# Head-norm gains moved behind the transposes, and the bf16 copy of a convolution fused into its last tap, in the mixer stage of a hybrid decoder layer

## The diff under test

The gain of the head norm is no longer multiplied in on the 128x512 tile; it is a 128x1 column (two heads of 64 stand on the 128 partitions after the transpose), applied by the operation that copies the transposed tile out of PSUM. The last tap of the convolution writes the bf16 tile XCb directly; the same tap is computed a second time, for all four channel groups, into the f32 tile XC, and the separate cast is gone. The inputs `gqb`/`gkb` (128x512) become `gqp`/`gkp` (128x1).

```diff
             def headnorm(src_ps, bsrc, Gb, dst, bdst):
...
-                P.op(DVE, TT_(TK[:].rearrange("p (h d) -> p h d", h=8), src_ps.rearrange("p (h d) -> p h d", h=8),
-                              SK[:, 16:24].unsqueeze(2).to_broadcast([128, 8, 64]), ALU.mult), reads=[bsrc, bSK], writes=[bTK])
-                P.op(DVE, TT_(dst, TK[:], Gb[:], ALU.mult), reads=[bTK, bPBT], writes=[bdst])
+                P.op(DVE, TT_(dst.rearrange("p (h d) -> p h d", h=8), src_ps.rearrange("p (h d) -> p h d", h=8),
+                              SK[:, 16:24].unsqueeze(2).to_broadcast([128, 8, 64]), ALU.mult), reads=[bsrc, bSK], writes=[bdst])
...
-                    P.op(DVE, CP_(KTt[:, :, t * 128:(t + 1) * 128], PM0[:, :, t * 128:(t + 1) * 128]), reads=[bPM0], writes=[bKTt])
+                    P.op(DVE, TS_(KTt[:, :, t * 128:(t + 1) * 128], PM0[:, :, t * 128:(t + 1) * 128], GKP[:, 0:1], None, ALU.mult), reads=[bPM0, bPBT], writes=[bKTt])
...
-                        P.op(DVE, CP_(QTt[:, :, t * 128:(t + 1) * 128], PM0[:, :, t * 128:(t + 1) * 128]), reads=[bPM0], writes=[bQTt])
+                        P.op(DVE, TS_(QTt[:, :, t * 128:(t + 1) * 128], PM0[:, :, t * 128:(t + 1) * 128], GQP[:, 0:1], None, ALU.mult), reads=[bPM0, bPBT], writes=[bQTt])
...
-                    for j in range(1, 4):
+                    for j in range(1, 3):
                         P.op(DVE, STT_(XC[:, c, :], XR[:, c, j:j + 256], CW[:, c, j:j + 1], XC[:, c, :], ALU.mult, ALU.add),
                              reads=[bXR, bXC, bC0], writes=[bXC])
+                    P.op(DVE, STT_(XCb[:, c, :], XR[:, c, 3:259], CW[:, c, 3:4], XC[:, c, :], ALU.mult, ALU.add),
+                         reads=[bXR, bXC, bC0], writes=[bXCb])
+                for c in range(4):
+                    P.op(DVE, STT_(XC[:, c, :], XR[:, c, 3:259], CW[:, c, 3:4], XC[:, c, :], ALU.mult, ALU.add),
+                         reads=[bXR, bXC, bC0], writes=[bXC])
                 P.op(DVE, CP_(XR[:, :, 0:3], XR[:, :, 256:259]), reads=[bXR], writes=[bXR])
-                P.op(DVE, CP_(XCb[:], XC[:]), reads=[bXC], writes=[bXCb])
```

More of the change, by code:

```diff
@@ L363, in build @@
     w_in = din("w_in", [D, 2560])
-    gqb = din("gqb", [128, 512])
-    gkb = din("gkb", [128, 512])
+    gqp = din("gqp", [128, 1])
+    gkp = din("gkp", [128, 1])
     cw = din("cw", [128, 4, 4])
@@ L483, in build @@
             PBT = sb("PBT", [128, NOWN, 32]); bPBT = Buf()
-            GQB = sb("GQB", [128, 512]); GKB = sb("GKB", [128, 512])
+            GQP = sb("GQP", [128, 1]); GKP = sb("GKP", [128, 1])
             X = [sb("X%d" % i, [128, 2, D]) for i in range(2)]; bX = [Buf(), Buf()]
@@ L525, in build @@
             P.dma(SP, PBT[:], pastb, writes=[bPBT])
-            P.dma(SP, GQB[:], gqb, writes=[bPBT])
-            P.dma(SP, GKB[:], gkb, writes=[bPBT])
+            P.dma(SP, GQP[:], gqp, writes=[bPBT])
+            P.dma(SP, GKP[:], gkp, writes=[bPBT])
             P.op(DVE, lambda e: e.memset(XR[:, :, 0:3], 0.0), writes=[bXR])
@@ L580, in chain1 @@
                              reads=[bWIN, bHT], writes=[bPK[bk]])
-                    headnorm(PK[bk][:], bPK[bk], GKB, KN[:], bKN)
+                    headnorm(PK[bk][:], bPK[bk], None, KN[:], bKN)
                     for pr in range(4):
                         P.op(PE, TR_(PM0[:, pr, t * 128:(t + 1) * 128], KN[:, pr * 128:(pr + 1) * 128], IDB[:]), reads=[bKN], writes=[bPM0])
-                    P.op(DVE, CP_(KTt[:, :, t * 128:(t + 1) * 128], PM0[:, :, t * 128:(t + 1) * 128]), reads=[bPM0], writes=[bKTt])
+                    P.op(DVE, TS_(KTt[:, :, t * 128:(t + 1) * 128], PM0[:, :, t * 128:(t + 1) * 128], GKP[:, 0:1], None, ALU.mult), reads=[bPM0, bPBT], writes=[bKTt])
                     bv = pkc[0] % 2; pkc[0] += 1
@@ L599, in chain1 @@
                                  reads=[bWIN, bHT], writes=[bPK[bq]])
-                        headnorm(PK[bq][:], bPK[bq], GQB, KN[:], bKN)
+                        headnorm(PK[bq][:], bPK[bq], None, KN[:], bKN)
                         for pr in range(4):
                             P.op(PE, TR_(PM0[:, pr, t * 128:(t + 1) * 128], KN[:, pr * 128:(pr + 1) * 128], IDB[:]), reads=[bKN], writes=[bPM0])
-                        P.op(DVE, CP_(QTt[:, :, t * 128:(t + 1) * 128], PM0[:, :, t * 128:(t + 1) * 128]), reads=[bPM0], writes=[bQTt])
+                        P.op(DVE, TS_(QTt[:, :, t * 128:(t + 1) * 128], PM0[:, :, t * 128:(t + 1) * 128], GQP[:, 0:1], None, ALU.mult), reads=[bPM0, bPBT], writes=[bQTt])
                         for pr in range(4):
@@ L952, in make_in_maps @@
         "w_in": f(w_in[0]),
-        "gqb": f(np.broadcast_to(np.tile(np.asarray(q_norm_g[0], np.float32), 8), (128, 512))),
-        "gkb": f(np.broadcast_to(np.tile(np.asarray(k_norm_g[0], np.float32), 8), (128, 512))),
+        "gqp": f(np.tile(np.asarray(q_norm_g[0], np.float32), 2).reshape(128, 1)),
+        "gkp": f(np.tile(np.asarray(k_norm_g[0], np.float32), 2).reshape(128, 1)),
         "cw": f(np.asarray(lru_conv_w[0], np.float32).reshape(4, 4, 128).transpose(2, 1, 0)),
```

## The computation

```python
z = h @ w_in[l]
q, k, v, xr, gr = jnp.split(
    z, [ATTN_WIDTH, 2 * ATTN_WIDTH, 3 * ATTN_WIDTH, 3 * ATTN_WIDTH + LRU_WIDTH], axis=-1)
q = rmsnorm(q.reshape(B, S, ATTN_HEADS, HEAD_DIM), q_norm_g[l])
k = rmsnorm(k.reshape(B, S, ATTN_HEADS, HEAD_DIM), k_norm_g[l])
v = v.reshape(B, S, ATTN_HEADS, HEAD_DIM)
attn = moba_attention(q, k, v)
xr = causal_dwconv(xr, lru_conv_w[l], lru_conv_b[l])
lru = rg_lru(xr, lru_wa[l], lru_ba[l], lru_wx[l], lru_bx[l], lru_lambda[l]) * jax.nn.gelu(gr)
```

## The kernel as it stood

| what | value |
|---|---|
| time, median of 2 runs | 4873.99 us (4870.8 to 4877.18) |
| the profiled execution's own time | 4922.05 us |
| its span, slowest core (all 8: 4857.5 to 4920.5) | 4920.5 us |
| PE busy | 3820.6 us (78%) |
| ACT busy | 3320.3 us (67%) |
| DVE busy | 2096.7 us (43%) |
| POOL busy | 910.5 us (19%) |
| first and last XCb copy (start) | 282.8 and 1484.6 us |

### One profiled run, no edit

One profiled execution on the slowest core, in us unless ns is written; L12 is line 12 of the kernel. 1 busy time (PEld: TensorE's weight loads), 2 busy tenths in 40 slices (PEclk: granted clock), 3 DMA queues, 4 the chain that ended last, 5 costly groups with the idle time before them and its releaser, 6 DMA issues. The chain is left out here.

```text
span 4920.5 us, 104246 instructions; the slowest of 8 cores (4857.5 to 4920.5 us)
## 1 busy us (share of the span) xinstructions
PE 3820.6 (78%) x32525; PEld 2210.2 (45%) x32688; DVE 2096.7 (43%) x4720; ACT 3320.3 (67%) x6462; POOL 910.5 (19%) x2107
## 2 busy tenths in 40 slices
PE   2565555666654999999999999977888888887887
PEld 0232223333332555555555555544555555555555
DVE  0377778887882000101010000004565565566566
ACT  0066656565555999898998999972665665566565
POOL 0000001101010000000000000001443444444355
PEclk9787768878786999999789999987787988879979
DMA  6521111111104120212212010013001100100100
GB/s 175 199 78 52 52 50 45 51 41 55 42 27 82 26 52 22 55 32 49 50 29 39 7 31 7 8 51 96 25 25 35 38 25 29 44 25 29 44 23 19
DMA packets 189372, 228.90 MB, mean 47 GB/s; under 512 B 101696, under 2 KB 135360, under 8 KB 187488
## 3 DMA queue, kind: packets, MB, share of 16 engines
q1 hardware_dynamic: 170960, 168.59, 12.4%
q0 software_dynamic: 17872, 53.63, 3.5%
HBM read 168.57 MB, written 53.61 MB: 45 GB/s over the span
## 5 line engine op out<-in xcount | busy, mean ns | idle before, releaser
L310 ACT ACTIVATE PP<-SB 128x512 bf16<-128x512 f32 x3264 | 1631.9, 634 | 117.3 <-PE OB L338 109.2
L338 PE MATMUL SB<-QX,KX 96*128 96x256 bf16 (+1 forms) x6528 | 1298.2, 278 | 30.3 <-DMA QX<-NS_s 30.0
L338 PE MATMUL OB<-VX,PP 128*128 128x65 bf16 x13056 | 956.0, 194 | 93.0 <-DVE AO L317 34.6
L338 PEld LDWEIGHTS OB<-VX,PP 128*128 128x128 bf16 x13056 | 663.9, 97 | 789.1 <-issue 758.8
L338 PE MATMUL PU<-HTD,WUP 128*128 128x256 bf16 x5984 | 913.7, 300 | 123.9 <-ACT UB L310 105.9
L328 DVE SCALAR_TENSOR_TENSOR ACC<-UB,FCW,ACC 128x256 f32<-128x256 f32 x1408 | 697.9, 526 | 407.5 <-ACT ACC L310 266.0
L338 PEld LDWEIGHTS PU<-HTD,WUP 128*128 128x128 bf16 x5984 | 610.4, 106 | 317.9 <-issue 204.4
L770 DVE RECIPROCAL RD<-OB 128x1 f32<-128x1 f32 x272 | 45.7, 168 | 1427.0 <-PE OB L338 953.1
L338 PE MATMUL PK<-WIN,HT 128*128 128x512 bf16 x1234 | 420.1, 441 | 150.4 <-DVE HT L318 52.1
L310 ACT ACTIVATE ACC<-UB,FCB,FCW 128x256 f32<-128x256 f32 x704 | 402.6, 594 | 126.7 <-DVE ACC L328 65.3
L338 PEld LDWEIGHTS SB<-QX,KX 96*128 96x128 bf16 (+1 forms) x6528 | 431.4, 99 | 55.3 <-issue 30.8
(11 more groups left out here) (118 smaller groups left out, 3742.0 us busy)
## 6 DMA issues: line engine op xcount, KB each, us to landing
X<-xs SPq DMA_DIRECT2D x32, 1024.0 KB, 4.8
WAS<-w_ada SPq DMA_DIRECT2D x12, 2048.0 KB, 15.2
WSW<-w_up SPq DMA_DIRECT2D x88, 256.0 KB, 3.3
XT<-xs SPq DMA_DIRECT2D x17, 1024.0 KB, 4.8
out<-XT POOLq DMA_DIRECT2D x16, 1024.0 KB, 5.0
WIS<-w_in SPq DMA_DIRECT2D x8, 1280.0 KB, 14.8
AT_s<-AO POOLq DMA_DIRECT2D x136, 64.0 KB, 3.0
AT<-AT_s SPq DMA_DIRECT2D x34, 256.0 KB, 3.7
```

Source lines behind the costliest of these rows:

```text
L310: f = _w(lambda e: e.activation(out=out, in_=in_, func=func, **kw), _fs(out))
L338: return _w(lambda e: e.matmul(out, lhsT=lhsT, rhs=rhs, start=start, stop=stop), _fs(rhs))
```

## On the chip

The kernel now needs 1.1% less time.

The kernel after takes 4825.69 us (median of 27 runs, 4811.43 to 4907.93), the kernel before 4888.2 us over 26 runs of the same series (4868.89 to 4961.26). The ratio is 0.9893 with a 95% interval of 0.9861 to 0.9924: 1.07% faster, which is 52 us of the 4873.99 us that the forecast started from. The forecast was 26 us (4848 us, range 4805 to 4885 us), so the time lies in the range and the gain is twice the predicted one.

What follows compares the result with a forecast made beforehand. Stage 1 was taken as bounded by VectorE, fullest but not saturated, and by chains through PE and ACT. 4874 - 22 (work) - 5 (chains) gave about 4847 us; predicted 4848 us, range 4805 to 4885 us.

Steps and rivals of the forecast that it cites:

- What bounds the stage: Stage 1, about 1200 us: VectorE fullest but a fifth waiting on chains through PE and ACT; work and chain length count.
- VectorE's work, 22 us less, one for one: Stage 1: 67 us of gain multiplies and 22 of casts removed, 61 of taps and 6 of copies added; 22 less.
- a gain multiply: Head norm in stage 1: 0.685 us each, removed 64 times for keys and 34 for queries, 67 us.
- a repeated tap: Convolution in stage 1: four more taps a block, 128 x 0.476 us, 61 us added.
- the gain column in the PSUM copy: Head norm's copy out of PSUM: the scalar column adds 0.06 us to 0.421 us, 98 times, 6 us.
- The chains, "about 5 us beyond the 22": Stage 1: key and query tiles reach transposes 0.68 us sooner, gate matmuls skip the cast; partly hidden, about 5 us gained.
- Attention and the channel stage stay as they are: After stage 1: both keep their instructions, so the forecast takes no gain or loss from them.
- The way to come out slower: repeated taps ahead of work that others need, 61 us: Build-time order in stage 1: repeated taps cost 1.9 us in each of 32 blocks, removed work hidden; +61 us, 4935 us.

Runs made afterwards that it cites:

- a second other order: Kernel before, operations unchanged, with the scheduler adding 210 instead of 200 to the latency of a TensorE operation in stage 1; 4902.27 us, ratio 1.001.

## Review

### Why the time was in the range and the gain twice the forecast

**The main cause.** The change shortens the serial stretch of VectorE work between ScalarE's copy of the recurrent input (XR) and the gate matmuls that wait for the bf16 convolution. In the 17 blocks with queries ("own" blocks) this stretch went in the mean from 13.85 to 11.6 us on core 0, while the rest of the block kept its 31.2 to 31.4 us; in the median of the cores such a block went from 45.3 to 43.0 us, and each of the other blocks from 31.9 to 30.6 us. From the end of the first block to that of the last the kernel took 1149 instead of 1200 us, 51 of the 57.6 us by which stage 1 ended sooner; most of the other 7 us lies ahead of the first block's end, which varies by 16 to 21 us from core to core in either kernel. The end of stage 1 accounts for all of the measured gain (ratio 0.9893, 52 us of 4874). Built in two other orders, the same pair of kernels differed at the end of stage 1 by 36.0 and 42.8 us, with the stretch shorter by 1.5 and 1.6 us. About 45 us is what the change is worth, and some 12 of the 57.6 us are the good luck of one order against another.

**How far this is shown.** That shorter chains and not less work made most of the gain is shown by the convolution part (last tap into the bf16 tile, repeated taps, no cast), which adds 39 us of VectorE work: put on the kernel before it moved the end of stage 1 forward by 21.8 us, and put on the kernel with the new head norm by 30 us. That this one stretch carries the gain is inferred from where the time went. With the convolution part alone the stretch lost 2.4 us and the rest of an own block grew by 1.6 us; with the head-norm part alone the stretch lost 0.2 us and the rest 0.8 us. A microsecond off the stretch is thus not always a microsecond off the block, and no run changed the stretch and nothing else.

**What bounds the stage.** The forecast said that VectorE is the fullest engine of stage 1 but not saturated, and that both its work and the chains through the other engines count. The runs bear it out: 61 us less work with the new head norm alone moved the end of stage 1 forward by 27.6 us, and the convolution part did so with more work. After the change VectorE is busy 78 and 83% of two long stretches, against 76 and 81% before. (TensorE and ScalarE, which the forecast had busy 51 to 63% in its rows, are busy 56 to 63% there; nothing hung on it.)

**VectorE's work, 22 us less, one for one.** The size of the work was right (its busy time fell by 19 us), and so were the terms: a gain multiply 0.68 us, a repeated tap 0.48 us, the gain column in the PSUM copy 0.06 us (480 against 421 ns). What failed is its price. With 98 multiplies put back on VectorE whose results nobody reads, 67 us, stage 1 grew by 21.5 us only, 0.32 us for each microsecond. At that price the 19 to 22 us are worth 6 to 7 us. The price is rough, since it comes from one order and the orders of one kernel spread over 31 to 38 us. The convolution part alone adds 39 us of work, and that kernel was still faster, 0.9952.

The Trainium skill, in "VectorE: DVE Perf Modes", section "The perf-mode tier table (the rule you actually need)", has f32 `tensor_tensor` at one result per cycle and the one-source operations faster. The trace agrees: 1.22 us for a two-source 128x1024 f32 multiply and 0.685 us for the cast of the same shape.

The gain could move at a tenth of its price because the copy out of PSUM is made anyway: the column added 0.06 us to it, where the multiply took 0.68 us.

**The chains, "about 5 us beyond the 22".** This is the step that was mis-sized. At 0.32 us for a microsecond of work, 45 us in the mean of three orders less 7 us for the work leaves about 38 us for the chains, seven to eight times the 5 us; and even at the forecast's own price of one for one, 23 us would be left. The forecast had looked for the price in one wait, 30.7 us in which TensorE stood idle for XCb; that wait only fell to 20.6 us. But the stretch ahead of it goes round once in every block, since the tiles exist once and the next block waits for this one, and what it gains need not show as idle time booked on its last step. It got shorter by the cast, by four of sixteen taps that run behind the start of the gate matmuls, and by the head-norm multiplies that stand among the taps, three before and one after in the own block looked at. How the gain divides between these was not measured.

The Trainium skill, in "VectorE: DVE Perf Modes", section "Rules for kernel authors", advises for chained operations to keep their number small. Here the number did not decide: the convolution part alone puts three more VectorE operations into a block (four taps for one cast), and the kernel with it took 4852.31 us at a ratio of 0.9952 (0.9916 to 0.9987).

**Attention and the channel stage stay as they are.** Right: between its first and last score matmul attention took 1750.3 us before and 1745.5 us after (medians of the cores), at a granted clock of 0.91 to 0.96 before and 0.99 after.

**The way to come out slower: repeated taps ahead of work that others need, 61 us.** With a rebuilt order this did not happen; the repeated taps run while the gates are computed. With all the new operations forced into the old sequence, the repeated taps ahead of the XR copy, it did in part: the first blocks took 32.9 instead of 31.9 us, stage 1 ended 20 us later, and the kernel took 1.003 (0.9982 to 1.0079) of before in spite of its smaller work. In 1135 us of stage 1 VectorE then stood idle for 267 us, against 245 us in the kernel before and 227 us in the kernel after. The mirror image, the old operations in the new sequence, took 1.0052 (1.0018 to 1.0087) of before. So the gain needs both the new operations and an order built for them.

**What was not in the forecast: the luck of the order.** The sum took the order as neutral. The kernel before, with a single constant of the scheduler changed from 150 to 145, took 0.9943 of its time, as much as the whole forecast gain; a second other order gave 1.001. The end of stage 1 spread over 38 us in three orders of the kernel before. The two parts of the change, alone, moved it by 27.6 us (head norm) and 21.8 us (convolution), 49.4 us together: each was measured in one order only, so how the 45 us divide between them is open within that spread. What does tie to the convolution part is the stretch itself (core 0): 11.45 us with that part alone, 13.7 us with the head-norm part alone, 13.8 to 14.3 us in every kernel with the old operations. The order counts there as well: with all new operations forced into the old sequence the stretch still took 13.3 us.

### What to carry to other kernels

In a pipeline with single buffers, find the stretch that goes round once in each iteration, and take what it gains or loses times the number of iterations as the most that it is worth: on the core where both were read, 2.25 us off it gave 2.1 us a block with the whole change, and 2.4 us off it gave 0.9 us with the convolution part alone. Spare work of the fullest engine, which idled a fifth of the time, cost about a third of its length here, in the one order measured. A duplicate computation paid here, since it took a conversion off that stretch and itself ran behind it. Where a scheduler fixes the order at build time, measure both kernels in two or three neighbouring orders before a gain of half a per cent is credited to an edit, and rebuild the order with the edit, since the same operations in the old order gained nothing here.

### What the runs showed of the hardware

- The granted TensorE clock in stage 1 differs between the cores of one execution. From 305 to 1440 us it was 0.77 on core 0 and 0.81 on core 3 of the kernel before:

```profile
305.00:1440.00 1135.00, 696.82 (x3939) 381.54 (x3940) 890.30 (x1919) 686.69 (x1279) 109.53 (x135) 0.77 0.15 47
```

```profile
305.00:1440.00 1135.00, 674.69 (x3959) 372.67 (x3957) 893.97 (x1924) 693.64 (x1290) 109.53 (x135) 0.81 0.15 48
```

  and 0.82 on core 0 of the kernel after:

```profile
305.00:1440.00 1135.00, 695.96 (x4077) 380.79 (x4077) 907.51 (x1994) 719.30 (x1326) 113.35 (x140) 0.82 0.17 49
```

  In the records the clock goes back and forth in each block between 0.5 (1.2 GHz) and 1.0 (2.4 GHz). It is hardly part of the gain: before, an own block took 45.1 us on the four cores at 0.79 to 0.81 and 45.4 us on the four at 0.74 to 0.77 (medians), against 43.0 us after. In another order of the kernel before, two cores at 0.76 and 0.77 took 46.1 us an own block and the six at 0.80 to 0.81 took 45.4 to 45.6 us.
- The mean own block repeats closely over the eight cores (42.8 to 43.02 us in the kernel after, 43.93 or 43.94 us in the one with the 98 multiplies put back, 44.6 to 45.5 us in the kernel before, whose cores had different clocks), so the time of a block resolves differences that the total, with intervals of 0.3% and more to either side, does not.
